# Two expert matrices requested earlier, nine extra products in the routing gap, and the share rows moved

### Which function is being tuned?

```python
for l in range(DEPTH):                                  # DEPTH = 2
    hn = rms_norm(h, attn_norm[l])
    ...
    h = h + merged @ w_out[l]
    h = h + hier_moe(rms_norm(h, ffn_norm[l]), ...)     # 64 experts
return rms_norm(h, final_norm)

def expert_block(args):                                 # in hier_moe
    tok, e = args
    xt = xf[tok]
    return (jax.nn.silu(xt @ w_gate[e]) * (xt @ w_up[e])) @ w_down[e]
```

### What was edited?

On SyncE the down matrix of expert 4 and the gate matrix of expert 5 are requested before the wait for `w_out`. TensorE computes nine products whose result is not used, between two parts of the product `place`, where it waits for the second half of the routing decision. The two products that spread codes and shares over all rows (`rows`), and VectorE's four copies of them, come after the first pair's gate and up products. ScalarE loads the row offsets of the first two experts into registers before it copies the gathered rows.

```diff
+N_IDLE = 9
-                def load_expert(b, e, part):
+                def load_expert(b, e, part, which=(0, 1)):
...
-                        for k, name in enumerate(("moe_w_gate", "moe_w_up")):
+                        for k in which:
+                            name = ("moe_w_gate", "moe_w_up")[k]
...
                     if b == 2:
+                        load_expert(4, 4, "d")
+                        load_expert(5, 5, "gu", (0,))
                         sp.wait_ge(S["g"], G_AT[("wo", 1)] + 1)
                     if b == NSLOT - 1:
                         sp.wait_ge(S["g"], G_AT[("ga", 3)] + 1)
-                    for part in ("gu", "d"):
-                        load_expert(b, b, part)
+                    load_expert(b, b, "gu", (1,) if b == 5 else (0, 1))
+                    if b != 4:
+                        load_expert(b, b, "d")
...
                 pe.matmul(place[:, 0:E], before, oh[:, 0, :], start=False, stop=False)
+                for _ in range(N_IDLE):
+                    pe.matmul(psA[:, 0:T], ident, cst[:, 0:T], start=True, stop=True)
                 pe.wait_ge(S["oh"], 2)
...
-                pe.wait_ge(S["diag"], 1)
-                g = G_use(pe, "rows")
-                for n in range(2):
-                    m = pe.matmul(g[:, n, :], ones, diag[:, 512 * n:512 * n + 512], start=True, stop=True)
-                m.then_inc(S["g"], 1)
+                def share_rows():
+
+                    pe.wait_ge(S["diag"], 1)
+                    g = G_use(pe, "rows")
+                    for n in range(2):
+                        m = pe.matmul(g[:, n, :], ones, diag[:, 512 * n:512 * n + 512], start=True, stop=True)
+                    m.then_inc(S["g"], 1)
...
                     gate_up(2 * first)
+                    if not first:
+                        share_rows()
...
+                act.wait_ge(S["tab"], 1)
+                begin = [first_row(b) for b in range(2)]
                 for i in range(4):
                     g, _ = G_ready(act, ("ga", i))
...
                     swiglu(2 * first)
+                    if not first:
+                        rows_of_shares()
```

More of the change, by code:

```diff
@@ L1356, in scalar, with first_row @@
                         .then_inc(S["gather_hi"], 1)
+                def first_row(b):
+                    at_ = tab[0:1, b:b + 1] if b < E else tabx[0:1, 1, b - E:b - E + 1]
+                    return act.value_load(at_, min_val=0, max_val=PAIRS)
                 act.wait_ge(S["gexp_in"], 1)
@@ L1364, in scalar, with inputs_of @@
                         .then_inc(S["xs_a"], 1)
-                def inputs_of(n):
+                def inputs_of(n, rows=None):
                     if n >= 2:
@@ L1370, in inputs_of @@
                     for x in range(2):
-                        b = 2 * n + x
-                        at_ = tab[0:1, b:b + 1] if b < E else tabx[0:1, 1, b - E:b - E + 1]
-                        c = act.value_load(at_, min_val=0, max_val=PAIRS)
+                        c = rows[x] if rows else first_row(2 * n + x)
                         act.activation(xe[:, n % 2, x], xs[:, :, bass.ds(c, CAP)], ACT.Copy).then_inc(S["xe"], 1)
@@ L1397, in y_out, with experts @@
                         .then_inc(S["ya"], 1)
-                def experts(first, last):
-                    for n in range(2 * first, 2 * first + 2):
-                        inputs_of(n)
+                def experts(first, last, begin=None):
+                    inputs_of(2 * first, begin)
+                    inputs_of(2 * first + 1)
                     tanh_gate(2 * first)
@@ L1419, in experts @@
                             round_piece(1, l + 1)
-                act.wait_ge(S["tab"], 1)
                 act.wait_ge(S["pad"], 1)
@@ L1424, in scalar @@
                 G_out_upto(act, ("ga", 3))
-                experts(0, NQUAD)
+                experts(0, NQUAD, begin)
                 with overflow(act):
@@ L1932, in vector, with rows_of_shares @@
                     rows_out(i)
[L1933 to L1937, removed]
+                def rows_of_shares():
+                    g, done = G_ready(dve, "rows")
+                    for k, v in enumerate((code1[:, :], code2[:, :], gain_a[:, :], gain_b)):
+                        m = dve.tensor_copy(v, g[:, k // 2, T * (k % 2):T * (k % 2 + 1)])
+                    m.then_inc(done, 1)
+                    dve.wait_ge(done, G_AT["rows"] // 2 + 1)
                 def share_of(q):
```

### What did one profiled run look like?

One profiled execution on the slowest core, in us unless ns is written; L12 is line 12 of the kernel. 1 busy time (PEld: TensorE's weight loads), 2 busy tenths in 40 slices (PEclk: granted clock), 3 DMA queues, 4 the chain that ended last, 5 costly groups with the idle time before them and its releaser, 6 DMA issues.

```text
span 1519.9 us, 16932 instructions
## 1 busy us (share of the span) xinstructions
PE 1406.8 (93%) x6466; PEld 692.6 (46%) x6466; DVE 529.7 (35%) x988; ACT 425.9 (28%) x837; POOL 48.0 (3%) x46
## 2 busy tenths in 40 slices
PE   6999999899989989889999999998999988989886
PEld 6977776622222222222289777674222222222222
DVE  5646766711111111111267476665111111111112
ACT  4655553211111111111256456422111111111111
POOL 0100004000000000000000000220000000000000
PEclk9999999899999999999999999998999999999998
DMA  7545445799999999999945444549999999999993
GB/s 226 194 163 169 162 171 206 285 395 420 421 421 421 419 421 420 420 421 421 381 141 174 161 164 140 193 170 386 421 421 421 420 421 421 420 421 421 421 421 152
DMA packets 107945, 488.82 MB, mean 322 GB/s; under 512 B 14593, under 2 KB 35153, under 8 KB 58706
## 3 DMA queue, kind: packets, MB, share of 16 engines
q1 hardware_dynamic: 107858, 487.65, 80.3%
HBM read 486.57 MB, written 1.05 MB: 321 GB/s over the span
## 4 chain that ended last, share of the span: by engine, by line
PE 44%; SPq 41%; DMA 5%; DVE 5%; issue 2%; ACT 2%; ACTq 0%; DVEq 0%
SPq L620 27%; SPq L625 13%; PE psA L705 10%; PE psA L1080 8%; PE psG L705 7%; PE psG L931 4%; DMA ew<-in_moe_w_up 4%; PE psT L1113 3%; PE psG L983 3%; DMA ring<-in_w_in 2%; PE psG L1126 2%; DVE a_lo L1513 1%; ACT a_hi L1195 1%; PE psG L772 1%; PE psT L868 1%
## 5 line engine op out<-in xcount | busy, mean ns | idle before, releaser
L1080 PE MATMUL psA<-ew,xe 128*32 128x512 f32 x2048 | 476.4, 623 | 67.1 <-DMA ew<-in_moe_w_up 53.9
L1080 PEld LDWEIGHTS psA<-ew,xe 128*32 128x32 f32 x2048 | 138.7, 114 | 401.8 <-issue 397.7
L1113 PE MATMUL psT<-ew,ptb 128*32 128x512 f32 x1024 | 232.1, 595 | 2.5 <-ACT ptb L1386 2.5
L1955 DVE SCALAR_TENSOR_TENSOR ptb<-ptb,psA 64x256 f32<-64x256 f32 x64 | 26.8, 419 | 485.4 <-ACT ptb L1380 485.4
L1380 ACT ACTIVATE ptb<-psA 64x256 f32<-64x256 f32 x64 | 24.2, 378 | 440.3 <-PE psA L1080 440.3
L1967 DVE COPY ysb<-psT 64x512 f32<-64x512 f32 x64 | 44.1, 689 | 273.6 <-PE psT L1113 273.5
L1513 DVE TENSOR_TENSOR a_lo<-ring,a_hi 128x2048 fp32r<-128x2048 f32 (+2 forms) x56 | 120.6, 2165 | 53.3 <-ACT a_hi L1195 52.8
L1113 PEld LDWEIGHTS psT<-ew,ptb 128*32 128x32 f32 x1024 | 54.0, 109 | 164.5 <-issue 161.2
L1126 PE MATMUL psG<-ysb,share 128*128 128x512 f32 x256 | 125.8, 616 | 3.0 <-DVE ysb L1967 3.0
L1396 ACT ACTIVATE ysb<-psT 64x512 f32<-64x512 f32 x64 | 37.8, 591 | 314.0 <-PE psT L1113 314.0
L1195 ACT ACTIVATE a_hi<-ring 128x2048 fp32r<-128x2048 f32 (+2 forms) x56 | 100.7, 1809 | 23.2 <-DMA ring<-in_w_in 20.5
(11 more groups left out here) (288 smaller groups left out, 1294.4 us busy)
## 6 DMA issues: line engine op xcount, KB each, us to landing
ew<-in_moe_w_gate SPq DMA_DIRECT2D x128, 1024.0 KB, 26.1
ew<-in_moe_w_up SPq DMA_DIRECT2D x128, 1024.0 KB, 26.9
ew<-in_moe_w_down SPq DMA_DIRECT2D x128, 1024.0 KB, 26.7
ring<-in_w_gate SPq DMA_DIRECT2D x32, 1024.0 KB, 5.5
ring<-in_w_in SPq DMA_DIRECT2D x20, 884.0 KB, 4.9
ring<-in_w_branch SPq DMA_DIRECT2D x8, 1024.0 KB, 5.0
ring<-in_w_out SPq DMA_DIRECT2D x8, 1024.0 KB, 10.6
ring<-in_nsa_w_k SPq DMA_DIRECT2D x4, 1024.0 KB, 5.5
```

Source lines behind the costliest of these rows:

```text
L1080: m = pe.matmul(psA[lo:lo + CAP, :], xe[:, h, x, c, :], w[x][:, :, c, :], start=(c == 0), stop=(c == KC - 1))
L1113: m = pe.matmul(psY[lo:lo + CAP, f, :], hidT[:, h, j, CAP * x:CAP * (x + 1)], w[x][:, j, 512 * f:512 * f + 512], start=(j == 0), stop=(j = ...
```

### What were the times without the change?

| | |
|---|---|
| median of 3 runs | 1522.35 us (1521.11 to 1523.63) |
| profiled execution: its own time, its span | 1521.7 us, 1519.9 us |
| TensorE matmul busy | 1406.8 us (93%) |
| VectorE, ScalarE busy | 529.7 us (35%), 425.9 us (28%) |
| mean granted TensorE clock | 0.97 |
| read from HBM | 486.57 MB, 321 GB/s over the span |
| chain that ended last | TensorE 44%, DMA requests of SyncE 41%, DMA 5% |

### What happened to the run time?

New time over old: 0.997, so close to no change.

| | before | after |
|---|---|---|
| median of 10 runs each, in turn on one chip | 1521.49 us (1518.30 to 1524.31) | 1517.03 us (1515.36 to 1518.42) |
| span of the profiled execution | 1519.9 us | 1516.6 us |
| mean granted TensorE clock | 0.970 | 0.978 |

The ratio is 0.997, with a 95% interval of 0.9961 to 0.9979: about 4.5 us faster, by the interval 3.2 to 5.9 us.

A forecast was written before the change was run, and what follows sets the result against it. The expert stage was taken as bound by the DMA queue at some 420 GB/s; 1.6 us sooner over two layers, weighed against a possible clock fall, summed to -1.2 us, hence 1521.2 us, range 1517.8 to 1525.2.

The forecast's parts named there:

- They too bring almost nothing: Decision gap before the gathers: nine products, some 4 us, gain almost nothing, as the third gather already waits 0.34 us for VectorE.
- The first two gathers made shorter: First two gather steps: nine products keep TensorE busy in place of the half clock, shortening both; no size given.
- The early requests bring nothing: DMA queue before the release: 2 MB requested early land expert 5 about 5 us sooner, but the queue waits 5 longer.
- The first expert products sooner, at the risk of the clock: Start at 302.87: 0.7 to 0.9 us sooner; a clock fall, somewhat the less likely, would cost about 2 us.
- The sum of what was considered, -1.2 us: Whole kernel: first expert products sooner, 1.6 us over two layers, set against the risk of a clock fall.

### Why was the prediction wrong?

**The outcome and its main cause.** The kernel became 4.5 us faster, 1517.03 against 1521.49 us; forecast were 1521.2 us, a gain of 1.2 us on the 1522.35 us known then, and a range from 1517.8 us. The main cause is the place of TensorE's last instructions. The final norm's two products stand right behind the branch that skips the overflow code. In the kernel before TensorE ran their first weight load and then nothing for 2.84 us, in which one block of instructions was transferred; in the changed kernel there is no such break, and the block comes while the products run. The profile's "issue" ahead of them fell from 3.42 to 0.85 us and they themselves from 2.74 to 1.99 us, together 3.3 us. With 18 products put into a branch that is never taken, and no other change, the kernel took 1517.11 us (ratio 0.9976, interval 0.9966 to 0.9986). With 46 such products added to the changed kernel, which bring the shift to 16,384 bytes, the gap was back at 3.70 us and the kernel took 1519.36 us.

That TensorE waits for this block is read from the times. In the four kernels with the break (before, early requests alone, moved rows alone, 46 products added) the transfer took 0.96, 1.19, 1.43 and 1.10 us, and the break 2.84, 3.11, 3.39 and 3.06 us: the break is 1.9 to 2.0 us longer than the transfer in each, and TensorE goes on 1.4 to 1.5 us after the transfer's end.

The Trainium skill, page "Runtime: NRT & Kernel Launch", section "Instruction fetch mechanics", says that engines get their code in blocks of 16 KiB (256 instructions), that crossing a border is mostly hidden, and that a taken branch to a block not at hand waits for its transfer. The runs agree on the size: a shift of 16,384 bytes brought the gap back, and the queue that carried it moved 0.92 MB in 56 packets, 16 KB each. On the cost they add that a border just behind a taken branch was not hidden: it took 2.84 to 3.39 us between two weight loads in the four profiles that had it. That the transfer is TensorE's own is inferred: the profile doesn't name the engine, but of the five compiled programs only TensorE's, 0.98 MB, is that large. Where the borders lie is inferred from the gaps as well.

**The step that failed: "They too bring almost nothing", said of the nine products.** It was judged from the gap where they execute. There it was nearly right: the third gather step waited for VectorE, before as after (0.34 and 0.72 us). But alone they made the kernel 4.1 us faster, by being 72 instructions that move the end of the program. With them taken out and 18 products that never execute put into the last branch instead, the changed kernel kept its gain, 1517.01 us. The sum lacked this term altogether: it put the nine products at nothing, and they measured 4.1 us. The row that points to it, 3.42 us of "issue" on the chain behind the last branch, stood in the trace of before; the prediction does not mention it.

**The first two gathers made shorter: held, but hardly.** The nine products did keep TensorE at full clock from 284 to 289 us (granted 1.00, before 0.50). But it then idled 2.17 us, and from 289 to 298 us the clock was 0.81, before 0.76, so the first two gather steps took 5.4 us in layer 0 in place of 5.8 us. The third started 6.1 us after the first in both kernels, as it waits for VectorE: what was won was waited away.

**The early requests bring nothing: held.** Alone they gave 1522.72 against 1521.13 us, ratio 1.001 (1.0 to 1.002). After the change the transfers stand still from 308 to 311.5 us, waiting for the release by the first pair's products. Forecast was that expert 5 lands 5 us sooner and the queue then waits 5 us longer; this size was off. With the early requests alone the last bytes ahead of experts 6 and 7 landed in layer 0 about 3.2 us sooner (late start taken off), and the queue stood still 4.1 us in place of 0.9. The rest was idle already at 298 to 302 us (150 GB/s, before 346), where expert 5's other two matrices still wait for the fourth gather step.

**The first expert products sooner, at the risk of the clock: held in kind.** Counted from the first gather step, they started 1.1 us sooner in layer 0 and 0.9 us in layer 1, where 0.7 to 0.9 us were estimated, and the clock fell ahead of them in one layer of two (8.76 us for 32 products in place of 7.06), a cost of 1.7 us where 2 were estimated. The moved share rows and loaded offsets alone changed nothing that can be measured: 1521.49 against 1521.13 us, ratio 1.0002 (0.9993 to 1.0011).

**The sum of what was considered, -1.2 us,** is near what the changed kernel gains when the gap at its end is brought back: ratio 0.9991, 1.4 us (0 to 2.7). That agreement may be luck: the interval reaches no gain at all, and neither the early requests nor the moved rows gained by themselves. How the 1.4 us divide between the parts stays open.

### What carries over to other kernels?

A change that adds or removes instructions has a second effect: it moves the code behind them. Where a program has a taken branch with little work behind it on the critical path, look in the chain of waits for "issue" there, for a weight load that stands apart from its product, and for a transfer of instructions between the two. Before crediting a small gain to the work that was changed, put as many instructions into a branch that is not taken; if the gain comes with that, it is the place, and the next edit can take it away again.

### What did the runs show of the hardware?

- Instructions that never execute made the kernel 3.7 us faster (ratio 0.9976), by shifting two products at the end by 4,608 bytes.
- The break cost twice in three of the four profiles that had it: the two products behind it took 2.74 us (granted clock 0.66) in the kernel before and 3.58 us (0.50) with the early requests alone and with the moved rows alone. With 46 products added to the changed kernel they took 2.06 us (0.88) behind a break of 3.06 us. Without the break it was 1.99 to 2.16 us (1.00 to 0.89).
- The break followed the transfer of one block of instructions: where the transfer took 0.96 to 1.43 us, the break took 2.84 to 3.39 us, always 1.9 to 2.0 us more.
- An idle spell of 1.91 us ahead of the first expert products was followed by a fall of the clock in one layer and by full clock in the other, in the changed kernel and in the one with the moved rows alone (8.76 and 7.06 us for the same 32 products).
